# A mixture-of-experts stage whose first 128 tokens gather their picked expert rows by indirect DMA and meet them on VectorE, while the dense expert products keep the other 384 tokens

## The diff under test

Tokens 0 to 127 leave the dense path, and tokens 128 to 511 stay in it. The one-hot spread steps, the gates and gelus in HBM, the `u` products, the gelu, the coefficients and the down products have 384 tokens instead of 512; a stashed block now follows every 4 spread steps instead of every 5.

For the first 128 tokens, one on each partition, VectorE computes the numbers of the 128 picked experts. GpSimd issues 128 indirect DMAs of `u` rows and then 128 of `v` rows, each of 128 rows of 4 KB (512 KB), into 4 buffers, one of which is the room of the cosine and sine tables; the tables of the second attention are loaded later for that. For each `u` tile VectorE does one 128x1024 product with a sum along the row, and for each `v` tile one 128x1024 multiply and add; these 256 operations stand between the gate product and the low half of the coefficients, some two for each expert block. TensorE turns the first 128 tokens of the activations to token-major ahead of the spread steps (32 small matmuls) and the result back at the end (8 transposes). A copy of the `u` table in row order is a further input.

```diff
-STASH_EVERY = 5
+STASH_EVERY = 4
+
+
+FETCHED = P
+DT = S - FETCHED
+DENSE = slice(FETCHED, S)
+FETCH_SLOTS = 4
...
-        for n, q0 in enumerate(range(tb * P, (tb + 1) * P, 4)):
+        for n, q0 in enumerate(range(max(tb * P, FETCHED), (tb + 1) * P, 4)):
...
+def fetched_work():
+
+    half = NKEYS // 2 - 3
+    work = {i: [("dot", s) for s in range(HK * i // half, HK * (i + 1) // half)] for i in range(half)}
+    work[half + 1] = [("weigh", 0)]
+    for i in range(half):
+        work.setdefault(half + 1 + i, []).extend(("acc", s) for s in range(HK * i // half, HK * (i + 1) // half))
+    return work
...
-        gates_dram = nc.dram_tensor("gates_scratch", [S // GT, P, NKEYS * GT], F32, kind="Internal").ap()
-        gelus_dram = nc.dram_tensor("gelus_scratch", [len(STASHED), P, S], F32, kind="Internal").ap()
+        gates_dram = nc.dram_tensor("gates_scratch", [DT // GT, P, NKEYS * GT], F32, kind="Internal").ap()
+        gelus_dram = nc.dram_tensor("gelus_scratch", [len(STASHED), P, DT], F32, kind="Internal").ap()
...
+        act_dense = [(hi[:, DENSE], lo[:, DENSE]) for hi, lo in act_hl]
+
+        y_tok, h_tok = act_f[:, :, 0, 0:P], act_f[:, :, 1, 0:P]
...
+        lists_at = ARENA - 3 * HK - (FETCH_SLOTS - 1) * D
+        pos[0] = lists_at
+        g_tok, a_tok = view(HK), view(HK)
+        expert_u = view(HK).bitcast(U32)
+        cos_sin = CONSTS["cos"][0]
+        fetch_mem = [view(D) for _ in range(FETCH_SLOTS - 1)] + [consts[:, cos_sin:cos_sin + D]]
...
-            a = CONSTS["cos"][0]
-            e.dma_start(consts[:, a:a + 2 * S], ins["tables2"]).then_inc(*up("tables_in", 0, 16))
...
+            w.wait_ge(*at("acc", HK - 1))
+            e.dma_start(consts[:, cos_sin:cos_sin + 2 * S], ins["tables2"]).then_inc(*up("tables_in", 0, 16))
...
+            def tokens_by_rows():
+
+                w.wait_ge(*at("ident_r", 0))
+                for half in range(2):
+                    b = bank(("h_tok", half), ("h_tok", half))
+                    for c in range(half * 4, half * 4 + 4):
+                        for k in range(2):
+                            last = e.matmul(b[:, c % 4 * P:(c % 4 + 1) * P], act_hl[c][k][:, 0:P], ident_r[:, :],
+                                            start=k == 0, stop=k == 1)
+                    last.then_inc(*up("h_turned", half))
...
-                    linear(place["peer_u", step[1]], ("stash", step[1]), act_hl, "x1", ("gelu", step[1]), hold=True)
+                    linear(place["peer_u", step[1]], ("stash", step[1]), act_dense, "x1", ("gelu", step[1]), hold=True)
...
-                elif step[0] == "pick" and step[2] == 1:
+                elif step[0] == "pick" and step[2] == 1 and step[1]:
...
-                    linear(place["peer_u", i], ("up", i), act_hl, "x1", ("dense_gelu", i))
+                    linear(place["peer_u", i], ("up", i), act_dense, "x1", ("dense_gelu", i))
+                elif step == ("begin", NKEYS - EG):
+                    w.wait_ge(*at("acc", HK - 1))
+                    for half in range(2):
+                        b = bank(("y_tok", half), ("res", ("fetched", half * 4 + 3)))
+                        for c in range(half * 4, half * 4 + 4):
+                            last = e.transpose(b[:, c % 4 * P:(c % 4 + 1) * P], y_tok[:, c, :], ident)
+                        last.then_inc(*up("y_turned", half))
                 elif step[0] == "down":
                     i0, c = step[1:]
-                    b = bank(("down", i0, c), ("res", ("down", i0, c)))
+                    b = bank(("down", i0, c), ("res", ("down", i0, c)))[:, 0:DT]
...
+                    sums = gsum.unsqueeze(2).broadcast_to([P, PEER_H, TOPK])
+                    if tb:
+                        e.tensor_tensor(g3, g3, sums, ALU.mult).then_inc(*up("gij", tb))
+                    else:
+                        numbers = part.rearrange("p h k -> p (h k)")
+                        e.tensor_tensor(g_tok.rearrange("p (h k) -> p h k", h=PEER_H), g3, sums,
+                                        ALU.mult).then_inc(*up("v_step"))
+                        step(e.scalar_tensor_tensor(numbers, gij[:, 1, :], float(NKEYS), gij[:, 2, :], ALU.mult, ALU.add))
+                        e.tensor_copy(expert_u, numbers).then_inc(*up("listed", 0))
...
+            def fetched(kind, s):
+
+                if kind == "weigh":
+                    w.wait_ge(*at("a_gelu", 0))
+                    e.tensor_tensor(a_tok, a_tok, g_tok, ALU.mult).then_inc(*up("weighed", 0))
+                    return
+                key = ("u" if kind == "dot" else "v", s)
+                k = fetch_ring.of(key)
+                row = fetch_mem[k].rearrange("p (c n) -> p c n", c=DC)
+                w.wait_ge(*at(f"fetch{k}_in", key))
+                if kind == "dot":
+                    w.wait_ge(*at("h_tok", 1))
+                    e.scalar_tensor_tensor(row, row, 1.0, h_tok, ALU.mult, ALU.mult,
+                                           accum_out=a_tok[:, s:s + 1]).then_inc(*up("dot", s))
+                    return
+                w.wait_ge(*at(*(("acc", s - 1) if s else ("weighed", 0))))
+                if s:
+                    last = e.scalar_tensor_tensor(y_tok, row, a_tok[:, s:s + 1], y_tok, ALU.mult, ALU.add)
+                else:
+                    last = e.tensor_scalar(y_tok, row, a_tok[:, 0:1], None, ALU.mult)
+                last.then_inc(*up("acc", s))
...
                     k, before = coef_ring.take(i, ("down", (i0, DC - 1)))
+                    for x in work.get(i, ()):
+                        fetched(*x)
                     low_half(("coef", i), a, [coef_mem[:, k, j, :] for j in range(2)], before)
...
+                    if st_[1] == NKEYS - EG:
+                        for c in range(DC):
+                            w.wait_ge(*at("y_turned", c // 4))
+                            e.scalar_tensor_tensor(res[:, c, 0:P], bank_of(("y_tok", c // 4))[:, c % 4 * P:(c % 4 + 1) * P],
+                                                   mod[:, 40 + c:41 + c], res[:, c, 0:P], ALU.mult,
+                                                   ALU.add).then_inc(*up("res", ("fetched", c)))
...
-                    e.scalar_tensor_tensor(res[:, c, :], bank_of(("down", i0, c)), mod[:, 40 + c:41 + c], res[:, c, :],
-                                           ALU.mult, ALU.add).then_inc(*up("res", ("down", i0, c)))
+                    e.scalar_tensor_tensor(res[:, c, DENSE], bank_of(("down", i0, c))[:, 0:DT], mod[:, 40 + c:41 + c],
+                                           res[:, c, DENSE], ALU.mult, ALU.add).then_inc(*up("res", ("down", i0, c)))
...
+                    if ("dot", HK - 1) in work.get(i, ()):
+                        w.wait_ge(*at("dot", HK - 1))
+                        e.activation(a_tok, a_tok, ACT.Gelu).then_inc(*up("a_gelu", 0))
...
+            w.wait_ge(*at("listed", 0))
+            for kind, table, used_by in (("u", ins["peer_u_rows"], "dot"), ("v", ins["peer_v"].rearrange("a p d -> (a p) d"), "acc")):
+                for s in range(HK):
+                    k, before = fetch_ring.take((kind, s), (used_by, s))
+                    for ev in before:
+                        w.wait_ge(*at(*ev))
+                    e.indirect_dma_start(fetch_mem[k], None, table, bass.IndirectOffsetOnAxis(expert_u[:, s:s + 1], 0)
+                                         ).then_inc(*up(f"fetch{k}_in", (kind, s), 16))
...
+        "peer_u_rows": g["peer_u"][0],
```

More of the change, by code:

```diff
@@ L40 @@
 assert S // SLC_BLOCK <= N_SELECT and WINDOW >= S
-ARENA = 23040
+ARENA = 23552
 SLOT = 1024
@@ L209, in gate_steps @@
                 tasks.append(("stash", left.pop(0), 1))
-        for t, stage in skew([x[2] for x in tasks]):
+        for t, stage in skew([x[2] for x in tasks]) if tasks else ():
             yield (*tasks[t][:2], stage)
@@ L266, in build @@
         act_r = sb("act_r", [P, DC, 2, S], F32R)
+        ident_r = sb("ident_r", [P, P], F32R)
         weights_r = sb("weights_r", [P, AHEAD + 1, 2, SLOT], F32R)
@@ L375, in build @@
         early_silu = arena[:, head_end:head_end + D]
-        silu_late = act_tail[:, :]
+        silu_late = act_f[:, DC - 1].rearrange("p k t -> p (k t)")
         lat = view(3 * S, 3, S)
@@ L385, in build @@
         ident16, mask16 = both16[:, 0:P], both16[:, P:2 * P]
+        lists_at = ARENA - 3 * HK - (FETCH_SLOTS - 1) * D
[4 more added lines that the diff above has]
+        fetch_mem = [view(D) for _ in range(FETCH_SLOTS - 1)] + [consts[:, cos_sin:cos_sin + D]]
         pos[0] = 0
-        g_t, i_t, j_t = (view(S) for _ in range(3))
+        g_t, i_t, j_t = (view(DT) for _ in range(3))
         topv = view(TB * HP * TOPK, TB * HP, TOPK)
@@ L391, in build @@
         topi = view(HP * TOPK, HP, TOPK)
-        cand = view(PEER_H * 256, PEER_H, 256)
+        picked = view(HK * TOPK)
+        cand = picked.rearrange("p (a b) -> p a b", a=PEER_H)
         fv = view(HK, PEER_H, TOPK)
@@ L400, in build @@
```

(42 more changed lines are left out.)

26 lines of the change are left out of this document (13 added, 13 removed).

## What the kernel has to compute

```python
def peer_ffn(h, w_q, sub_keys, u_tab, v_tab):      # h is (512, 1024)
    ...
        q = (hb @ w_q).reshape(C, PEER_HEADS, 2, PEER_DK_HALF)             # 8 heads
        s = jnp.einsum('thpd,hpnd->thpn', q, sub_keys)                     # 2 x 128 sub-keys
        sv, si = lax.top_k(s, PEER_TOPK)                                   # 16
        cand = sv[:, :, 0, :, None] + sv[:, :, 1, None, :]
        ...
        fv, fpos = lax.top_k(cand, PEER_TOPK)
        eidx = ...                                # 8 x 16 = 128 experts of 16384 for each token
        g = jax.nn.softmax(fv, axis=-1)
        u = u_tab[eidx]
        a = jax.nn.gelu(jnp.einsum('ted,td->te', u, hb), approximate=False)
        coef = g * a
        vv = v_tab[eidx]
        return jnp.einsum('te,ted->td', coef, vv)
```

## Where the time went without the edit

| | |
|---|---|
| median of 3 runs | 3429.4 us (3426.16 to 3432.24) |
| the profiled execution's own time | 3432.64 us |
| its span | 3430.8 us |
| granted TensorE clock, mean | 0.938 |
| TensorE (PE) busy | 3025.3 us, 88% |
| its weight loads (PEld) busy | 2373.2 us, 69% |
| VectorE (DVE) busy | 1872.7 us, 55% |
| ScalarE (ACT) busy | 1141.3 us, 33% |
| GpSimd (POOL) busy | 62.3 us, 2% |
| line 657, the helper of all split products, in the chain that ended last | 65% |
| DMA packets | 353.80 MB, 103 GB/s over the span |

### One profiled run, no edit

One profiled execution on the slowest core, in us unless ns is written; L12 is line 12 of the kernel. 1 busy time (PEld: TensorE's weight loads), 2 busy tenths in 40 slices (PEclk: granted clock), 3 DMA queues, 4 the chain that ended last, 5 costly groups with the idle time before them and its releaser, 6 DMA issues.

```text
span 3430.8 us, 35309 instructions
## 1 busy us (share of the span) xinstructions
PE 3025.3 (88%) x13276; PEld 2373.2 (69%) x13276; DVE 1872.7 (55%) x3997; ACT 1141.3 (33%) x2315; POOL 62.3 (2%) x70
## 2 busy tenths in 40 slices
PE   4786579798889899999999999999999898878887
PEld 2463357686678688888888888868888678744445
DVE  5566647878875555556555544444444332265553
ACT  2222323264565333323323323332222221223342
POOL 0010000000000000000000000000000000010000
PEclk8898689899999899999999999999999996789999
DMA  5214212243444443444434433313223221100001
GB/s 185 70 55 137 72 74 74 86 151 132 148 172 157 163 153 126 150 150 142 150 131 157 135 123 120 106 57 99 95 96 98 71 82 68 49 7 13 13 13 43
DMA packets 154777, 353.80 MB, mean 103 GB/s; under 512 B 10480, under 2 KB 77552, under 8 KB 152176
## 3 DMA queue, kind: packets, MB, share of 16 engines
q1 hardware_dynamic: 145392, 305.40, 26.9%
q10 hardware_dynamic: 9216, 46.14, 3.5%
HBM read 303.27 MB, written 48.23 MB: 102 GB/s over the span
## 4 chain that ended last, share of the span: by engine, by line
PE 78%; DVE 14%; ACT 4%; issue 2%; DMA 1%; SPq 0%; ACTq 0%; DVEq 0%
PE banks L657 65%; PE banks L765 3%; PE banks L845 2%; DVE small L1158 1%; PE banks L699 1%; ACT arena L1704 1%; PE banks L971 1%; DVE weights_r L1021 1%; ACT arena L1558 1%; DVE ring_mem L1065 1%; PE banks L908 1%; DVE arena L1166 1%; PE banks L948 1%; DMA ring_mem<-in_ada_w 1%; PE banks L904 1%
## 5 line engine op out<-in xcount | busy, mean ns | idle before, releaser
L657 PE MATMUL banks<-act_r,weights_r 128*128 128x512 f32 x6384 | 1517.4, 398 | 87.7 <-DVE weights_r L1021 47.9
L657 PEld LDWEIGHTS banks<-act_r,weights_r 128*128 128x128 f32 x6384 | 1217.2, 192 | 361.9 <-issue 53.4
L1021 DVE TENSOR_TENSOR weights_r<-ring_mem,weights_r 128x512 fp32r<-128x512 f32 x581 | 376.9, 692 | 671.2 <-ACT weights_r L1522 671.0
L657 PE MATMUL banks<-arena_r 128*128 128x512 f32 x3072 | 710.8, 392 | 10.3 <-DVE arena_r L1021 10.3
L657 PEld LDWEIGHTS banks<-arena_r 128*128 128x128 f32 x3072 | 578.6, 188 | 136.1 <-DVE arena_r L1021 11.9
L1522 ACT ACTIVATE weights_r<-ring_mem 128x512 fp32r<-128x512 f32 x581 | 331.6, 621 | 629.0 <-PE banks L657 347.5
L1558 ACT ACTIVATE arena<-banks 128x512 f32<-128x512 f32 (+4 forms) x301 | 158.2, 537 | 320.5 <-PE banks L657 165.6
L1522 ACT ACTIVATE arena_r<-ring_mem 128x512 fp32r<-128x512 f32 x256 | 146.5, 623 | 241.1 <-PE banks L657 126.2
L1361 DVE SCALAR_TENSOR_TENSOR res<-banks,mod,res 128x512 f32<-128x512 f32 x256 | 178.4, 744 | 87.8 <-PE banks L657 87.8
L1021 DVE TENSOR_TENSOR arena_r<-ring_mem,arena_r 128x512 fp32r<-128x512 f32 x256 | 163.9, 688 | 24.6 <-ACT arena_r L1522 24.3
L1612 ACT ACTIVATE arena<-banks,small 128x128 f32<-128x128 f32 (+3 forms) x176 | 92.5, 526 | 246.3 <-DVE small L1158 246.2
(11 more groups left out here) (169 smaller groups left out, 2338.2 us busy)
## 6 DMA issues: line engine op xcount, KB each, us to landing
ring_mem<-in_peer_u SPq DMA_DIRECT2D x128, 512.0 KB, 6.1
ring_mem<-in_peer_v SPq DMA_DIRECT2D x128, 512.0 KB, 6.1
gates_scratch<-arena ACTq DMA_DIRECT2D x16, 2048.0 KB, 6.6
arena<-gates_scratch SPq DMA_DIRECT2D x32, 1024.0 KB, 6.8
ring_mem<-in_a_w_in SPq DMA_DIRECT2D x64, 512.0 KB, 3.6
ring_mem<-in_ada_w SPq DMA_DIRECT2D x48, 512.0 KB, 3.8
gelus_scratch<-arena ACTq DMA_DIRECT2D x48, 256.0 KB, 2.2
sq_mem<-gelus_scratch SPq DMA_DIRECT2D x48, 256.0 KB, 5.4
```

What stands on the lines that cost most here:

```text
L657: last = e.matmul(out_, a, b, start=start and n == 0, stop=stop and n == len(pairs) - 1)
L1021: last = e.tensor_tensor(lo, src[:, piece], hi.bitcast(F32), ALU.subtract)
```

## Measured

Change in run time: +1.9%.

The changed kernel takes 3495.12 us (median of 4 runs, 3490.37 to 3501.74), beside 3430.82 us of the kernel before on the same chip: ratio 1.0187, 95% interval 1.016 to 1.0214. It is 1.9% slower, where 3215 us was forecast. The profiled execution has a span of 3499.9 us and a mean granted clock of 0.886 (0.938 before).

The account below looks back on a forecast made before the run. The prediction took TensorE to bound the dense stage and lead the gate stage, and summed 3429 - 180 (dense stage) + 20 (late rows) - 65 (gate stage) + 10 (turning tokens, late tables) to about 3215 us, range 3120 to 3370.

Parts of the forecast that it names:

- the stall of the dense stage: Dense stage: VectorE and TensorE can't overlap perfectly; 3 us on most of the 32 groups, 80 us in all.
- three sums: Dense stage after the change: TensorE about 873 us, VectorE about 855 us, DMA engines about 85% busy.
- late gathered rows: Dense stage: fetched rows that arrive late may cost VectorE another 20 us.
- narrower products: Dense stage: 4992 matmuls cut to 384 columns save 260 us, counted as 180 us after imperfect overlap.
- The rest of the sum: Other terms of the 3215 us forecast: 260 us less TensorE work, 65 us less ahead of it, 10 us more.
- turning tokens and late tables: Turning the first tokens' activations and loading tables later: about 10 us more.
- The matmuls at 384 columns: Dense stage: each narrowed matmul takes 175 ns instead of 227, 52 ns less.
- VectorE's operations: Dense stage: 256 added operations of 1024 elements at about 1.22 us each, 312 us in all.
- The gate stage: Ahead of the dense stage: 32 of 128 spread steps go and 48 stashed blocks narrow, 65 us less.
- The gathers: Strongest counter-case: indirect DMAs of 128 rows take over 4.6 us each, VectorE waits, kernel near 3500 us; slower 0.11.
- a warning's number: The kernel time of near 3500 us given for indirect DMAs that each take over 4.6 us.

## Review

### Why the prediction was wrong

**The cause of the measured outcome is the order of SyncE's loads.** In the first 96 blocks of the dense stage SyncE loads every second block's gelu back into one of two buffers, and waits for the buffer in program order ahead of the next expert loads. The change put some 2.3 us of fetched-row work for each block (two operations) on VectorE ahead of the operation that frees that buffer, and the expert loads landed in 9.2 us instead of 6.4 (`v` rows, median from 1300 to 1700 us). With this the ring (expert rows land, are split, gate product, fetched rows, low half, buffer free, next expert loads issued, landing) took 39 us for four blocks where TensorE had some 26 us of work, by an estimate from its 180 ns a matmul, and TensorE was busy for only 72% (1500 to 1600 us). With the loads of the gates and gelu tiles issued two steps later, and nothing taken out, the kernel took 3183.5 us instead of 3495.1: 312 us less, and 7.3% faster than the kernel before. With the gelu tiles alone one step later it took 3354 us.

**The step that failed is the stall of the dense stage.** The prediction compared three sums, TensorE's 873 us, VectorE's 855 us and a DMA share of 85%, and priced the stall between them by the 6 coefficient tiles: 3 us for most groups of four blocks, 80 us in all, and 20 us for late gathered rows. The wait of SyncE for the gelu and gate buffers ahead of the expert loads was not in it, and neither was a slower landing of these loads; both stood at nothing without a reason. The kernel before takes 1116 us from its first gate product to its last; with 180 us less for narrower products and 20 more for late rows the prediction had 956 us, and the changed kernel took 1258 us, some 300 more. In the first 96 blocks alone it took 963 us, 194 more than the kernel before.

**The rest of the sum describes the kernel without that wait.** With the loads issued two steps later the stage took 944 us, and the kernel 3183.5 us, 1% below the forecast of 3215. Taken by these three parts, no two errors cancelled there: the dense stage gave 172 us where 160 was forecast, the part ahead of it 73 us where 65 was, and the part behind it took 3 us less where 10 us more were allowed for turning tokens and late tables.

**The sign in the profile was there and was passed over.** In the kernel before, SyncE waited 347 of 400 us in the dense stage, most of it, 201 us, for the low half that frees a gelu buffer, and the rest for the gate product that frees a gate buffer. Since TensorE had no idle time these waits cost nothing, but they said that the loads were issued just behind VectorE's progress. A change that lengthens VectorE's work for each block by about half (some 2.3 us on 4.8, which is its 610 us for 128 blocks) had to be carried through that wait.

**The matmuls at 384 columns** were taken at 175 ns. In the undisturbed window of the changed kernel, 534 matmuls took 95.9 us, 180 ns each at a clock of 0.97; without the rows' bytes and VectorE time the best window shows 572 in 99.25 us, 174 ns each at 1.00. The mechanism held and so did its size. In the stretch where TensorE starved a matmul took 202 ns. The Trainium skill ("TensorE: Matmul & The Clock Gate", section "Wait — 56ns, not 53.3ns?") gives N ÷ 2.4 GHz plus about 2.5 ns, which would be 215.7 ns at 512 columns and, by the same formula, an estimate of 162.5 ns at 384; the measured 226 ns (442 matmuls in 100 us, each with its weight load) and 174 ns lie 10 and 11 ns above it, and the measured ones decide here; the difference between the two, 52 ns, agrees with the formula's 53.

**VectorE's operations** were taken at 1.22 us; the products measure 1222 ns plus 85 ns for reading the sum, the multiply-adds 1282 ns. The price held within 7%.

**The gate stage** was to give 65 us; it gave 73 us, with the turning of the tokens in it (16 small matmuls by the code, not 32). Behind the last block the changed kernel takes 0.9 us more than the kernel before, so the late tables cost nothing that shows.

**The gathers** were feared most: over 4.6 us each would have made the kernel slower, at 3500 us. The time came out there, but not by this way. A gather's issue took GpSimd 1.4 us and its rows landed in 6.4 us (median of all; 4.6 to 11.8), four in flight, and VectorE waited 3.4 us in all for rows between 1150 and 2250 us. GpSimd waited for VectorE, not the other way round. With the loads issued two steps later GpSimd made 30 to 33 gathers in 100 us, some 3.2 us each, and VectorE waited 13.6 us for rows between 1100 and 2000 us. That a warning's number agrees with the result says nothing of its mechanism.

**Contention** was a link and not the whole cause. With only the first 4 gathers made the `v` loads landed in 5.3 us and 170 us were gained; with the operations cut to 128 elements, 123 us; with both, 338 us. The two act on one ring, its landing and its VectorE work, and either gives back a part; how the 44 us by which both together exceed their sum (294 us) come about, no run separates. With the ring opened the kernel carries both, at 0.88 DMA share, only 27 us above the kernel that has neither, and its `v` loads land in 7.6 us, faster than the changed kernel's 9.2 us at a share of 0.61, so the mean share alone doesn't set a landing here. The Trainium skill ("DMA: Bandwidth & Descriptors", section "SWDGE vs HWDGE vs iDMA") says that inside each DMA engine the queues for GpSimd's and for SyncE's transfers are different ones, served in turns; the slower landing of SyncE's expert loads while gathers are in flight, 9.2 against 5.3 us, agrees with that, though no run here tells turns from a plain lack of bandwidth while both are in flight.

**The clock** fell where TensorE waited: between 1053 and 1900 us the granted clock was 0.83 in the changed kernel and 0.97 with the loads later, and a matmul took 202 ns and 180 ns of busy time. It followed the waits: it is at 0.97 again from 2100 us on in the changed kernel itself, where TensorE is fed. Whether the slower matmuls added to the loss isn't shown: from 1053 to 2016 us TensorE was idle for 288 of 963 us and matmuls were no part of the chain shown, so they were not what held this stage.

**Moving VectorE's operations was the wrong cut.** With the fetched rows behind the low half the kernel still took 3484.8 us, with a ratio that can't be told from the changed kernel's: the operations of one of every two blocks stayed in the ring, and the `v` loads landed in 11.1 us, for a reason that stays open.

### What to carry to other kernels

When work is moved to an engine with idle time, follow not only the sums of each engine but what each in-order queue waits for, and put the new work's length into that ring: a load queue that waits for a buffer of one kind holds back all the loads behind it. Long waits of the load queue that cost nothing now are the place to look first. If two suspected costs each give back a part of the loss when they are taken out, neither is the cause alone; the chain of waits tells whether they lie on one ring, and the sum of the savings does not. A ring is better opened at its cheapest link, here the order of two kinds of loads, than shortened: with both costs taken out the first 96 blocks took 653 us, with the order changed 652.

### What the runs showed of the hardware

With the ring open, the core moved 313 to 324 GB/s over whole windows of 100 us at a DMA share of 0.88, gathers of 4 KB rows and direct loads together, with TensorE at 92 to 96% and a granted clock of 0.98 to 1.00; nothing in the kernel before had gone beyond 177 GB/s in a window of the dense stage. A gather of 128 rows of 4 KB to 128 partitions landed in 6.4 us in the changed kernel and 7.3 us in this one (medians of all, beside other loads); the direct loads of the same size landed in 6.1 us in the kernel before and, in the changed kernel, in 5.6 us (`u`) and 8.8 us (`v`).
